# A hybrid decoder layer on eight cores: the change of stage without GpSimd's drain, gate weights on a semaphore of their own, ScalarE's copies behind its sums

### Which function is being tuned?

```python
def layer(x, ...):
    m, s_gla_new, s_ret_new = mixer_block(rmsnorm(x, g_pre_mix), ...)
    x = x + rmsnorm(m, g_post_mix)
    x = x + rmsnorm(cross_attn(rmsnorm(x, g_pre_xa), mem_k, mem_v, w_xq, w_xo), g_post_xa)
    hf = rmsnorm(x, g_pre_ffn)
    x = x + rmsnorm(jnp.square(jax.nn.relu(hf @ w_up)) @ w_down, g_post_ffn)
    return x, s_gla_new, s_ret_new
# in mixer_block: z = h @ w_in, split into two linear-attention branches and gates, of it 16 columns ga_low:
    log_alpha = jax.nn.log_sigmoid((ga_low @ w_gla_a2 + b_gla_a).astype(jnp.float32)) / GLA_TAU
# x_prompt (8, 2048, 1024), x_sample (128, 8, 1024), memory 256 tokens, hidden 4096, all float32
```

### Which lines change?

For the change from stage 2 to 3, GpSimd no longer drains and counts up; the other engines wait for shorter lists of engines, TensorE for none. The gate weights come from the host as 128 x 128 and are loaded on a semaphore of their own, which the gate products wait for. ScalarE copies turned tiles, and gate products, some tiles later than before; TensorE's gate products come later likewise, and one weight load is issued at tile 7 instead of 9.

```diff
-    def others(self, engine, e, n):
+    def others(self, engine, e, n, names=None):
-        for o in self.of:
+        for o in names or self.of:
...
 def pe_mixer(pe):
         pe.wait_ge(*ld_cb("all"))
...
             for j in range(5):
-                if t == min(4 * j + 3, 16):
-                    for i in range(max(0, t - 3), t + 1):
+                if t == min(4 * j + 6, 16):
+                    for i in range(4 * j, min(4 * j + 4, 17)):
                         pe.wait_ge(*hT_done(i))
+                    pe.wait_ge(*ld_ga("all"))
                     pe_chunk(pe, ("gal", j))
...
 def act_mixer(act):
-            if n and (n - 1) % 2:
-                hT_copy(act, n - 1)
-            for j in range(5):
-                if n == min(4 * j + 3, 16) and j:
-                    gal(act, j - 1)
+            if n > 3 and n % 2 == 0 and n < 18:
+                hT_copy(act, n - 3)
+            if n == 17:
+                hT_copy(act, 15)
+            if n in (8, 12, 16):
+                gal(act, n // 4 - 2)
+        gal(act, 3)
         gal(act, 4)
+        hT_copy(act, 17)
...
 def pool_mixer(pool):
-        pool.dma_start(out=m.wga[:], in_=w_ga.ap().rearrange("(k p) n -> p k n", p=128)).then_inc(*ld_cb.dma("all"))
+        pool.dma_start(out=m.wga[:], in_=w_ga.ap().rearrange("p (k n) -> p k n", k=8)).then_inc(*ld_ga.dma("all"))
...
-            if n == 9:
+            if n == 7:
                 load_w(pool, 1)
...
 def sync(sp):
-        phase.end(sp, "sp", 2)
+        phase.done(sp, "sp", 2)
+        phase.others(sp, "sp", 2, ("pe", "act", "dve"))
+        sp.wait_ge(*g_2("x", "f", *xo_order(3)[-1]))
...
 def gpsimd(pool):
-        phase.end(pool, "pool", 2)
+        phase.others(pool, "pool", 2, ("pe", "act", "dve", "sp"))
...
 def tensor(pe):
-        phase.end(pe, "pe", 2)
+        phase.done(pe, "pe", 2)
...
 def scalar(act):
-        phase.end(act, "act", 2)
+        phase.done(act, "act", 2)
+        phase.others(act, "act", 2, ("pe", "dve"))
...
 def vector(dve):
-        phase.end(dve, "dve", 2)
+        phase.done(dve, "dve", 2)
+        phase.others(dve, "dve", 2, ("pe", "act"))
```

More of the change, by code:

```diff
@@ L152, in emit @@
     memp = din("memp", [256, D])
-    w_in = din("w_inh", [8, D, D]); w_ga = din("w_ga", [D, 16])
+    w_in = din("w_inh", [8, D, D]); w_ga = din("w_ga", [128, 128])
     w_a2 = din("w_a2", [16, 512]); b_a = din("b_a", [1, 512])
@@ L338, in emit @@
     phase = Phases(sig)
-    ld_c = sig("ld_const"); ld_gp = sig("ld_premixrow"); ld_cb = sig("ld_constbf"); ld_x = [sig("ld_x%d" % i) for i in range(5)]
+    ld_c = sig("ld_const"); ld_gp = sig("ld_premixrow"); ld_cb = sig("ld_constbf"); ld_ga = sig("ld_gatelow"); ld_x = [sig("ld_x%d" % i) for i in range(5)]
     ld_w = [sig("ld_wslot%d" % i) for i in range(3)]; ld_gain = {a: sig("ld_gain" + a) for a in "GR"}
@@ L628, in pe_mixer @@
         pe.wait_ge(*ld_cb("all"))
-        order = list(range(17)) + [17, 18]
-        for n, t in enumerate(order):
+        for n in range(19):
+            t = n
             pe.wait_ge(*d_xn(t))
@@ L2331 @@
     shared = {
-        "w_inh": w_inh, "w_ga": np.ascontiguousarray(wi[:, O_GA:O_GA + 16]), "w_a2": f(w_gla_a2)[0], "b_a": f(b_gla_a)[0].reshape(1, 512),
+        "w_inh": w_inh, "w_ga": np.ascontiguousarray(wi[:, O_GA:O_GA + 16].reshape(8, 128, 16).transpose(1, 0, 2)).reshape(128, 128), "w_a2": f(w_gla_a2)[0], "b_a": f(b_gla_a)[0].reshape(1, 512),
         "g_gh": f(g_gla_head)[0].reshape(1, D), "g_rh": f(g_ret_head)[0].reshape(1, D),
```

### What did one profiled run look like?

How to read it: one execution, slowest core, us unless ns; L and a number is a source line. 1 busy time by engine, 2 the same in 40 slices (tenths; PEclk the granted TensorE clock), 3 DMA queues, 4 the chain that set the end, 5 groups by cost and what they waited for, 6 DMA issues and landing times.

```text
span 1794.0 us, 28711 instructions; the slowest of 8 cores (1779.8 to 1794.0 us)
## 1 busy us (share of the span) xinstructions
PE 1468.6 (82%) x8816; PEld 805.5 (45%) x8940; DVE 812.9 (45%) x1605; ACT 621.9 (35%) x1220; POOL 483.2 (27%) x685
## 2 busy tenths in 40 slices
PE   3579897889777978988686778777669999999997
PEld 1345454445444544545444444343224444545453
DVE  4366666656666567665443443534321130313040
ACT  3434252344333344433343454433411130313030
POOL 3232223223323243223532424351410201110102
PEclk9699998999899999999898989887889999999999
DMA  8753323222602342348573707274999201111100
GB/s 206 161 109 100 102 47 73 77 66 64 109 24 89 96 68 57 118 102 158 169 133 59 177 13 163 85 133 91 165 165 169 83 12 65 48 53 36 65 25 35
DMA packets 105771, 169.13 MB, mean 94 GB/s; under 512 B 7636, under 2 KB 59860, under 8 KB 105624
## 3 DMA queue, kind: packets, MB, share of 16 engines
q0 software_dynamic: 36496, 61.94, 22.2%
q1 hardware_dynamic: 69128, 105.36, 18.6%
HBM read 182.54 MB, written 46.66 MB: 128 GB/s over the span
## 4 chain that ended last, share of the span: by engine, by line
PE 59%; DVE 11%; issue 10%; DMA 7%; ACT 6%; POOL 4%; POOLq 2%; DVEq 1%; ACTq 0%; SPq 0%; another core or an unknown queue 0%
PE ps L485 17%; PE ps L2093 12%; PE ps L2187 12%; PE ps L1461 4%; PE ps L490 2%; DMA xscr<-t 2%; PE ps L2175 2%; POOLq L78 1%; DVE t L911 1%; PE ps L1491 1%; PE ps L1446 1%; DMA t<-mscr 1%; DMA t<-cmv 1%; PE ps L1530 1%; DVE t L951 1%
## 5 line engine op out<-in xcount | busy, mean ns | idle before, releaser
L485 PE MATMUL ps<-t 128*128 128x256 bf16 (+1 forms) x2664 | 453.3, 322 | 4.2 <-issue 1.8
L485 PEld LDWEIGHTS ps<-t 128*128 128x128 bf16 x2720 | 266.3, 100 | 155.7 <-issue 29.6
L2093 PE MATMUL ps<-t 128*128 128x384 bf16 (+1 forms) x1280 | 239.3, 350 | 17.6 <-POOLq L78 17.0
L1166 POOL TENSOR_SCALAR t<-t 128x1 f32<-128x1 f32 (+1 forms) x140 | 32.4, 232 | 670.2 <-ACT t L2203 383.4
L2187 PE MATMUL ps<-t 128*128 128x512 bf16 x939 | 207.9, 381 | 4.5 <-DVE t L2218 3.4
L2093 PEld LDWEIGHTS ps<-t 128*128 128x128 bf16 x1280 | 125.4, 98 | 129.5 <-issue 21.9
L2113 DVE SCALAR_TENSOR_TENSOR t<-ps,t 128x384 bf16<-128x384 f32 (+1 forms) x160 | 97.3, 610 | 150.9 <-ACT t L2105 150.9
L1220 POOL TENSOR_TENSOR t<-t 128x512 f32<-128x512 f32 x64 | 82.5, 1289 | 305.2 <-DVE t L965 304.5
L812 ACT ACTIVATE t<-ps 128x512 f32<-128x512 f32 x136 | 80.5, 592 | 205.9 <-PE ps L485 204.6
L2187 PEld LDWEIGHTS ps<-t 128*128 128x128 bf16 x960 | 94.3, 98 | 117.8 <-issue 6.2
L2105 ACT ACTIVATE t<-ps 128x384 bf16<-128x384 f32 (+1 forms) x160 | 85.1, 532 | 165.5 <-PE ps L2093 158.8
(11 more groups left out here) (163 smaller groups left out, 1980.3 us busy)
## 6 DMA issues: line engine op xcount, KB each, us to landing
t<-xp SPq DMA_DIRECT2D x32, 512.0 KB, 6.2
t<-w_inh POOLq DMA_DIRECT2D x8, 2048.0 KB, 18.2
xscr<-t SPq DMA_DIRECT2D x17, 512.0 KB, 5.1
t<-xscr SPq DMA_DIRECT2D x17, 512.0 KB, 3.7
t<-sgla SPq DMA_DIRECT2D x16, 512.0 KB, 7.2
oglas<-t SPq DMA_DIRECT2D x16, 512.0 KB, 3.2
t<-sret SPq DMA_DIRECT2D x16, 512.0 KB, 6.9
orets<-t SPq DMA_DIRECT2D x16, 512.0 KB, 3.4
```

The lines of the kernel that those rows point to most:

```text
L485: mm = pe.matmul(out=bank(b)[:, off:off + w], lhsT=m.hT[:, k, c0 + i * 128:c0 + (i + 1) * 128], rhs=sl[:, k, w0:w0 + w], start=(k == 0), s ...
L2093: mm = pe.matmul(out=bank(up_bank(b, r))[:, 0:128 * T].rearrange("p (i t) -> p i t", i=T), lhsT=w[:, k, (f % 4) * 128:(f % 4) * 128 + 128] ...
```

### What were the times without the change?

| what | value |
|---|---|
| time, median of 3 runs | 1794.56 us (1792.59 to 1801.54) |
| profiled execution: time / span of the slowest core | 1795.56 / 1794.0 us |
| mean granted TensorE clock, by core | 0.927 to 0.930 of full speed |
| busy share of the span: PE, DVE, ACT, POOL | 82%, 45%, 35%, 27% |
| shares of the chain of waits | PE 59%, DVE 11%, issue 10%, DMA 7%, ACT 6%, POOL 4%, POOLq 2% |

### What happened to the run time?

The edit hardly moved the run time (-0.43%).

| | before | after |
|---|---|---|
| median of 20 runs, us | 1795.46 (1790.11 to 1875.91) | 1788.45 (1780.86 to 1878.73) |
| after / before | | 0.9957 (95% interval 0.9944 to 0.997) |
| profiled execution: time / span of the slowest core, us | 1795.56 / 1794.0 (core 4) | 1787.12 / 1785.6 (core 2) |
| granted clock, die 0 / die 1 (median of cores) | 0.928 / 0.927 | 0.921 / 0.930 |

The kernel became 0.43% faster, 7.7 us, where 17 were forecast.

A forecast was written before the change was run, and what follows sets the result against it. The prediction took nearly full DMA engines to limit the start and the change to the feed-forward, and TensorE and its chains the mixer. Sum: 1794.6 - 9 (start) - 8 (change of stage) = 1777.5 us, range 1768 to 1787.

The forecast's parts named there:

- The start: Mixer's start: gate weights off the first transposes' path and fewer ScalarE stops bring the first z product 9 us earlier.
- ScalarE's stops: At the start: ScalarE no longer stops for gate sums ahead of the last tiles' squares, some 3 us more.
- The change of stage: Change to the feed-forward: GpSimd's drain wait falls, but TensorE waits for w_dn instead; gain of 8 us, not 17.
- an empty gap of 8 us: Change to the feed-forward: DMA engines stand some 8 us empty between full stretches, so the stream moves 8 us ahead.
- The carry through the mixer: Mixer behind the first z product: bound by TensorE and chains starting there, so the start's 9 us should carry through.
- The way to no gain: Earlier weight load delays x, mixer starts no earlier, w_dn still lands at 1388 us: 1796 us; 0.13 within 0.5%.

### Why was the prediction wrong?

**The measured outcome.** The kernel fell from 1795.46 to 1788.45 us (0.9957, 7.7 us). The larger part comes from the start of the mixer: the new start alone, with the old change of stage, gave 0.9963, 6.6 us (4.3 to 9.0). The new change of stage alone gave 0.9978, 3.9 us (1.3 to 6.5). The two multiply to 0.9941, and the whole change measured again in a later set of runs gave 0.9944, 10.0 us. So the parts add up, at three fifths of the 17 us that were forecast; in the first set of runs die 0 had a lower clock besides. The main cause of the shortfall is the change of stage: the loads of w_dn, which end this stretch, landed only 3 us earlier, where 8 were forecast.

**The start, forecast at 9 us: right in its mechanism, too large.** The prediction said that the transposes stand for the gate weights' load, that the rest of the start is filled by the x tiles' transfers, and that the 16.69 us of the load would therefore give back only what the DMA engines had lost. That is what happened: the first z product, which follows the start's tiles, came at 70.4 us on the mean of the cores, and what the chain shows ahead of it are the x tiles and the memory rows. Over the eight cores the same 15.0 MB had been moved by about 62 us instead of 70; by the tenths of the DMA rows the engines' idle time in them fell from about 9 to about 4 us, and the rest was moved faster. The size was taken from one core: z at 80.38 us on the slowest one, where it did come 10.4 us earlier. Over the cores of that profile it lay between 73.4 and 82.3 (mean 78.4), and in the profile with the old start and the new change of stage its mean was 75.8. So z came about 6 us earlier on the mean: 77.1 in the two profiles with the old start, 71.1 in the five with the whole new one. Of the forecast's 9 us, 3 were for ScalarE's stops; this term isn't shown, for the gate weights' load alone brought z to 71.5 us already, and 4.3 us of time (2.3 to 6.3). As the interval of the whole start reaches 9.0, that 9 was too much is likely, not certain. A gain measured on the latest core is not what the others, or the next run's slowest core, have to give. The Trainium skill's "DMA: Bandwidth & Descriptors", Specifications, gives 512 B as the smallest transfer at line rate. The load agrees in direction: on core 4 its 64 KB of float32 (32 KB as they land) took 16.69 us when read in rows of 64 bytes, and 7.8 to 10.5 us in rows of 512 in the profiles with the new layout.

**The change of stage, forecast at 8 us: the step that failed.** The prediction saw that w_dn's loads queue behind w_up's pieces and would hold TensorE, and counted on the stream moving ahead by the whole of an empty gap of 8 us. Both terms of that step came out smaller. Counted from the first up product, the loads were issued 10 to 11 us earlier (at 31 us for 42), not some 16, as GpSimd now waits for SyncE and its store; and the last one landed only about 3 us earlier (108 for 111), not 8. The row that the forecast read its 8 us from gives 6.9 (two empty slices of 3 us and one at seven tenths). Worked out from such tenths on all cores, the DMA engines' idle time from 20 to 60 us after the first up product did fall from 6.7 to 0.7 us, but in the last 8 us ahead of the last landing, when not all engines are busy any more, it rose from 2.0 to 4.1. In the stretch from 5 us after the first up product to the last landing they lost about 12 us before and about 8.5 after: what closed was worth 3 to 4 us. The rest of the stretch is bytes: 18.1 MB landed at 175 GB/s, as 18.0 MB at 170 before. TensorE's 17 us of waiting became 9 to 10 us for VectorE and 4 to 6 for w_dn. The stretch from the first up product to the end of the down products of the first two tiles, called the block, took 113.9 to 115.3 us in the three profiles with the new change of stage alone or with the whole change, for 116.3 to 118.1 in the three with the old one: some 2.5 us.

**The new wait that isn't the cause.** The largest new row is TensorE's wait for VectorE, which stands for a gain row that it needs much later; that load is issued behind the landing of a store, which took 7.83 us. With this wait moved to where the row is used, TensorE's wait for VectorE fell to 0.6 us and that for w_dn rose from 4 to 6 us to 13.9, and the block stayed at 115.5. With w_dn read from a bf16 buffer on top of that, w_dn's waits went to nothing, the block to 97.8 us and the time to 0.9844. So the main cause of the small gain at the change of stage is shown: the stream of w_dn, read as float32, sets the end of the block, and every wait ahead of it is only another place to stand. As the eight pieces of 2.1 MB of float32 landed 6.8 to 6.9 us apart on the mean of the cores, some 305 GB/s were read for them on each core (an estimate from those two numbers). The Trainium skill's "DMA: Bandwidth & Descriptors", Specifications, gives about 358 GB/s as the limit of HBM for a core. The traces lie near that figure: those 305 GB/s, beside other transfers, and 302 to 370 GB/s in the full slices of 3 us with the bf16 source, of which one is above it. Whether HBM or the DMA engines' conversion holds the float32 stream wasn't tried.

**The carry through the mixer.** The prediction let the start's gain run through. It did where the clock was the same: the mixer took 734 us on both dies when the changed kernel was measured again, as before the change. In the first set's profile the granted clock between 98 and 830 us was 0.93 to 0.94 on die 0 and 0.95 on die 1, and die 0's mixer took 740.7 us for 733.5. Over that set's runs the means were 0.924 and 0.929; with the new start alone, and with the changed kernel measured again, both dies were equal. So the change doesn't bring the low clock by itself. That it took part of the gain in the first set is likely from the mixer's 7 us, but the two intervals of the ratio (0.9944 to 0.997 and 0.9922 to 0.9965) overlap, and why the first set had it stays open.

**The way to no gain** that the prediction named, an earlier weight load that delays the x tiles, didn't come: z moved as far with the weight load at tile 7, in the new start alone, as with it left at tile 9, in the gate weights' load alone (71.1 and 71.5 us on the mean of the cores).

### What carries over to other kernels?

When a drain or barrier is taken away, read what the next consumer needs last: if it is a stream of transfers, the gain is how much earlier the stream's last byte lands, which is the idle time of the DMA engines that the change really removes, not the wait and not how much earlier the transfers are issued. Count that idle time over all cores and in fine slices, and don't size a gain on the latest core. A new wait that heads the list after a change may cost nothing: move it, and see whether the time moves.

### What did the hardware show unexpectedly?

- GpSimd's drain behind three loads that it had issued took 26.62 us on core 4; the DMA engines emptied at about 1314 us and the drain ended at 1316.04. Issuing nine further loads with the first ones still under way took 0.77 to 0.95 us each, as issues took before.
- Loads that convert float32 to bf16 moved mostly 160 to 220 GB/s (counted as bytes that land) with the DMA engines full, and bf16 to bf16 302 to 370. Counted as bytes read the two are close: in the changed kernel's stretch 12.6 MB landed from float32 are 25.2 MB read, and with the other queue's 5.4 MB these are 30.6 MB in 103 us, of which some 8.5 were idle, an estimated 320 GB/s.
- One die can run a whole set of executions at a slightly lower mean granted clock (0.924 beside 0.929); in that set's profile its mixer took 7 us longer. In a later set the same kernel had 0.931 on both dies.
